# Sample rows of w_out in two column halves, a new order of w_out's first sums, and layer norm's affine steps behind the next tile's first sum

## The chip, the cores and the metric

One Trainium2 chip, 8 of its cores, each with its own engines: PE (TensorE, the matrix engine), VectorE (DVE in the rows), ScalarE (ACT), GpSimd (POOL) and SyncE (SP), and the DMA engines. All eight run the same program on different data and exchange nothing. The metric is the device time in microseconds of the slowest core, lower is better.

## The reference, cut to what matters

One layer of a streaming encoder. Core b has prompt stream b (2048 rows of 2048) and two sample streams (32 rows each, 64 together).

```python
z = jnp.einsum('btd,de->bte', x, w_in) + b_in
q, k, v, g_attn, x_lru, g_lru = jnp.split(z, SPLIT_POINTS, axis=-1)
...
u = jnp.concatenate([o_attn.astype(x.dtype) * jax.nn.silu(g_attn),
                     h.astype(x.dtype) * jax.nn.silu(g_lru)], axis=-1)
y = _layer_norm(DEEPNORM_ALPHA * x + jnp.einsum('bte,ed->btd', u, w_out), ln_g, ln_b)
```

o_attn is attention over a band of keys (16 query heads, 4 key heads), h a gated linear recurrence (LRU) along the rows, behind a convolution of width 4. Layer norm takes mean and variance over the 2048 columns of a row and then multiplies by ln_g and adds ln_b.

## The kernel before

A core does its rows in two passes of 1024 prompt rows; pass 1 has the 64 sample rows as well (1088 columns of the transposed input `xT`). Within a pass:

- *Blocks of w_in.* 34 blocks of 128 output columns (x, K, g, q, a by their kind, `BLOCKS`), 16 matmuls deep (contraction 2048), in two or three groups of up to 512 rows, at L523. Each group is one bank of PSUM; three banks (0 to 2) go round. ScalarE moves each group out (`group`, L775 to L800), VectorE and ScalarE do convolution, gates and scan. V is made with `xT` as the weights (`v_tile`, L536), a tile of 128 rows at a time; the sample rows are a ninth tile, one stream after the other (L541).
- *Attention.* Units of 64 queries by 8 heads: scores (S, L617), exponentials on ScalarE (E), transposes of the probabilities (T, L642), values (V, L668) and the transpose of the result (O, `o_turn`, L681). Which step stands where between the blocks is a table of letters (`HALVES`), which is unchanged; in both passes it ends with T, O, V, O: the last unit's values and then its turn.
- *w_out.* y = u @ w_out for tiles of 128 rows (8 in pass 0, 9 in pass 1, the ninth with the 64 sample rows). Tile t and column group cg (512 columns) are summed in bank 4 (t mod 2) + cg, 16 matmuls (L689): 8 over the LRU rows (`woB`), 8 over the attention rows (`woA`). The first two tiles do their LRU halves first, since `woA`, which lies over the LRU's buffers, is loaded only when these are free. VectorE adds alpha x to each sum (L1173), takes the mean (L1178, L1181); ScalarE squares the tile (L899, written into the four banks of that tile, so that they are free for tile t+2 only after it) and takes the root (L902); VectorE takes the reciprocal (L1186) and does two affine steps, (y - mean) * ln_g (L1156) and * 1/std + ln_b (L1161), called the tail. SP stores the tile and then loads x's rows of tile t+4 into the same one of four buffers `yy`. SP runs its list in order: a load that waits for a store holds the next store back.
- *Between the passes* ScalarE, GpSimd and SP wait until all y tiles of pass 0 are stored, as q, the gate weights, the biases and K's last group lie over `yy` (L775 is the first such write).

Each engine's order is written out by hand with semaphores. The tail of tile t-1 stands behind the mean of tile t:

```python
if t >= 1:
    tail(t - 1)
e.wait_ge(yrt_a.sem, k + 1)
n = rs_d.on(e.reciprocal(out=lnst[0:nr, yb, 7:8], in_=lnst[0:nr, yb, 7:8]))
```

In pass 1 the states (h and the last convolution inputs) are transposed by `states` (L699) into banks 6 and 7 ahead of w_out, and SP's first load of y waits for that.

## Time and profile before

| | |
|---|---|
| runs | 946.94, 947.53, 947.53 us; median 947.53 |
| the profiled execution | 948.46 us; its slowest core's span 947.4 us |
| spans of the cores | 942.8, 944.8, 940.5, 944.8, 942.3, 946.0, 946.4, 947.4 us |
| mean granted clock of TensorE | 0.986 to 0.989 |
| busy on the slowest core | PE 888.9 us (94%), VectorE 574.0, ScalarE 522.9, GpSimd 71.4 |
| PE at L523 (w_in) | 2528 matmuls, 465.5 us |
| PE at L689 (w_out) | 1088 matmuls, 256.6 us |

The span runs from the first to the last instruction of a core, and the profiled time lies 1.06 us above the slowest one. All rows are of that core (7). Busy time of PE counts the pipeline's full length of a matmul (379 ns for 512 columns), while matmuls in a row start every 216 ns; so the timeline, which merges a row of equal instructions into one line with start, length and count, tells more than the mean. A number in brackets is the time for which the engine stood idle before, with what ended it by the semaphores.

### The profile page before, as it was taken

To read this page: it belongs to the slowest core of one execution; us is meant where nothing else is said; L and a number is where in the kernel's file an instruction comes from. 1 tells how busy PE (TensorE), PEld (TensorE's weight loads), DVE (VectorE), ACT (ScalarE), POOL (GpSimd) and SP (SyncE) were. 2 spreads that over 40 slices of the span, in tenths; PEclk is the share of its full clock that TensorE was granted. 3 is DMA by queue.
4 is the path that set the end of the run, shared out by engine and by line. 5 is a ranking of instruction groups with operands and counts; after the bars stand their busy time and mean duration, and the time that the engine had idled before them with its cause. 6 is when DMAs were issued, how large, how long until landed. Compare 5 with 4: busy or idle time off the path is not lost.

```text
span 947.4 us, 17336 instructions; the slowest of 8 cores (940.5 to 947.4 us)
## 1 busy us (share of the span) xinstructions
PE 888.9 (94%) x5928; PEld 480.6 (51%) x5928; DVE 574.0 (61%) x1082; ACT 522.9 (55%) x886; POOL 71.4 (8%) x137
## 2 busy tenths in 40 slices
PE   4789999999999989999989999999999997999993
...
DMA packets 27069, 103.06 MB, mean 109 GB/s; under 512 B 4188, under 2 KB 7388, under 8 KB 20648
## 3 DMA queue, kind: packets, MB, share of 16 engines
...
q14 instruction: 35, 0.29, 0.1%
...
## 4 chain that ended last, share of the span: by engine, by line
PE 76%; DVE 7%; DMA 6%; issue 5%; ACT 4%; POOL 2%; DVEq 0%; ACTq 0%; POOLq 0%; SPq 0%
PE p_PS L523 38%; PE p_PS L689 25%; DMA s_wb<-win 5%; PE p_PS L642 3%; PE p_PS L536 3%; PE p_PS L668 2%; PE p_PS L617 2%; PE p_PS L580 1%; ACT s_P L857 1%; DMA yp<-s_yy 1%; DVE s_yy L1156 1%; PE p_PS L681 1%; POOL s_w L1203 1%; POOL s_xT L1200 1%; DVE s_gA L921 1%
## 5 line engine op out<-in xcount | busy, mean ns | idle before, releaser
L523 PE MATMUL p_PS<-s_xT,s_wb 128*128 128x512 bf16 (+2 forms) x2528 | 465.5, 340 | 7.2 <-DMA s_wb<-win 3.4
L523 PEld LDWEIGHTS p_PS<-s_xT,s_wb 128*128 128x128 bf16 x2528 | 239.7, 98 | 198.0 <-issue 13.4
L899 ACT ACTIVATE p_PS<-s_yy,s_lnst 128x2048 f32<-128x2048 f32 (+1 forms) x17 | 33.5, 1972 | 216.0 <-DVE s_lnst L1181 216.0
L689 PE MATMUL p_PS<-s_woB,s_uT 128*128 128x512 bf16 (+1 forms) x544 | 130.4, 388 | 4.3 <-ACT p_PS L899 4.3
L689 PE MATMUL p_PS<-s_woA,s_uT 128*128 128x512 bf16 (+1 forms) x544 | 126.2, 379 | 0.0
L1173 DVE SCALAR_TENSOR_TENSOR s_yy<-s_yy,p_PS 128x512 f32<-128x512 f32 (+1 forms) x68 | 44.9, 683 | 115.2 <-PE p_PS L689 100.2
L857 ACT ACTIVATE s_P<-s_ssc,s_negm 128x193 bf16<-128x193 f32 (+3 forms) x272 | 100.3, 449 | 9.2 <-DVE s_osb L1056 8.8
L689 PEld LDWEIGHTS p_PS<-s_woB,s_uT 128*128 128x128 bf16 (+1 forms) x544 | 54.4, 100 | 71.8 <-issue 11.3
L689 PEld LDWEIGHTS p_PS<-s_woA,s_uT 128*128 128x128 bf16 (+1 forms) x544 | 53.6, 99 | 63.8
L1196 POOL DMA_DIRECT2D s_wb<-win x62 | 33.0, 542 | 654.7 <-PE p_PS L523 643.3
L913 DVE SCALAR_TENSOR_TENSOR s_gbuf<-s_tA,s_gbuf 128x512 f32<-128x512 f32 (+2 forms) x40 | 23.8, 598 | 91.7 <-ACT s_gbuf L800 91.3
L868 ACT COPY s_PTs<-p_PS 128x1024 bf16<-128x1024 bf16 x68 | 68.7, 1011 | 9.2 <-PE p_PS L642 8.8
L1034 DVE TENSOR_TENSOR s_ssc<-p_PS,s_bias 128x768 f32<-128x768 f32 (+2 forms) x68 | 62.5, 919 | 10.0 <-PE p_PS L617 9.9
L1039 DVE TENSOR_REDUCE s_nmx<-s_ssc 128x4 f32<-128x768 f32 (+2 forms) x68 | 62.7, 922 | 7.7 <-DVE s_ssc L1034 0.9
L966 DVE SCALAR_TENSOR_TENSOR s_xc<-s_xl,s_cst,s_xc 128x1024 f32<-128x1024 f32 (+1 forms) x48 | 63.3, 1318 | 3.4
L798 ACT ACTIVATE s_tA<-p_PS,s_bth 128x512 f32<-128x512 f32 (+2 forms) x80 | 48.7, 608 | 25.7 <-PE p_PS L523 22.1
L642 PE MATMUL p_PS<-s_identb,s_P 128*128 128x128 bf16 (+1 forms) x528 | 48.3, 222 | 0.8 <-ACT s_P L857 0.7
L506 PE MATMUL p_PS<-s_xT,s_w 128*128 128x512 bf16 x128 | 31.8, 393 | 18.1 <-DMA s_xT<-xt 18.0
L791 ACT ACTIVATE s_xl<-p_PS,s_cst 128x512 f32<-128x512 f32 (+1 forms) x32 | 19.7, 625 | 50.8 <-PE p_PS L506 40.9
L642 PEld LDWEIGHTS p_PS<-s_identb,s_P 128*128 128x128 bf16 (+1 forms) x528 | 34.2, 103 | 16.4 <-issue 2.5
L1161 DVE SCALAR_TENSOR_TENSOR s_yy<-s_yy,s_lnst,s_lnb 128x2048 f32<-128x2048 f32 (+2 forms) x19 | 40.2, 2125 | 3.1 <-DVE s_yy L1156 3.1
L1156 DVE SCALAR_TENSOR_TENSOR s_yy<-s_yy,s_lnst,s_lng 128x2048 f32<-128x2048 f32 (+1 forms) x17 | 39.8, 2341 | 3.6 <-DMA s_lnb<-lnb 3.6
...
## 6 DMA issues: line engine op xcount, KB each, us to landing
...
```

The source lines that it names most:

```text
L523: ins = e.matmul(PS[:, b, 0:hi - lo], lhsT=wpart(p, i, k), rhs=xT[:, k, lo:hi], start=(k == 0), stop=(k == 15))
L642: ins = e.transpose(pt[r0:r1, col + w * 128:col + (w + 1) * 128], P[:, u % 2, w, k0:k0 + r1 - r0], identb[:])
L689: ins = e.matmul(PS[0:nr, b, :], lhsT=uT[:, k, t * 128:t * 128 + nr], rhs=rhs, start=(k == 8), stop=(k == 7))
L798: t_a.on(e.activation(out=tA[s % 2][:, 0:hi - lo], in_=src, func=AF.Tanh, bias=bih, scale=0.5))
L857: ins = e.activation(out=P[:, u % 2, w, ko_:ko_ + nk + 1], in_=ssc[:, u % 2, w, ko_:ko_ + nk + 1], func=AF.Exp, scale=0.125, bias=negm[:, ...
L868: pc_a.on(e.copy(out=PTs[:, u % 2, :], in_=PS[:, 5, :].bitcast(BF16)))
L966: lr_d.on(e.scalar_tensor_tensor(out=xc[:, 0:w], in0=xl[:, i:i + w], scalar=cw[:, c, i:i + 1], in1=xc[:, 0:w], op0=ALU.mult, op1=ALU.add))
L1034: k = tt_d.on(e.tensor_tensor(out=here.rearrange("p (h a) k -> p h a k", h=2), in0=PS[:, 3:5, 0:384].rearrange("p h (a k) -> p h a k", a=2 ...
L1039: k = tt_d.on(e.tensor_reduce(out=nmx[:, u % 2, :], in_=here, axis=AX.X, op=ALU.max, negate=True))
L1156: n = tail_d.on(e.scalar_tensor_tensor(out=yy[0:nr, yb, :], in0=yy[0:nr, yb, :], scalar=lnst[0:nr, yb, 5:6], in1=lng[0:nr, :], op0=ALU.add ...
L1161: tail_d.on(e.scalar_tensor_tensor(out=yy[0:nr, yb, lo:hi], in0=yy[0:nr, yb, lo:hi], scalar=lnst[0:nr, yb, 7:8], in1=lnb[0:nr, lo:hi], op0 ...
L1173: n = yev_d.on(e.scalar_tensor_tensor(out=part, in0=part, scalar=ALPHA, in1=PS[0:nr, (t % 2) * 4 + cg, :], op0=ALU.mult, op1=ALU.add, accu ...
```

## The change

Five edits:

1. PE does the LRU halves of tile 0 (all four column groups) ahead of the last unit's turn, and in pass 1 ahead of the states, and then those of tile 1. SP's first y load, which waits for the states, moves with them.
2. The attention halves of tiles 0 and 1 are done in the order of `FIRST_TILES` (tile, column group) instead of column group by column group with both tiles each.
3. VectorE does reciprocal and affine steps of tile t-1 behind the first of tile t's four sums. Tile 0's stay behind tile 1's mean. The last tile of pass 0 does its first affine step ahead of its root, into another buffer (`y_from`), and the second in four parts of 512 columns with a store each.
4. V's sample tile holds both streams' 64 rows at once: one group of 16 matmuls instead of two; `Vn` and its staging are laid out to match.
5. The sample rows of w_out: the column groups 0 and 2 are summed in one bank, on PSUM partitions 0 to 63 and 64 to 127, then 1 and 3 in another, the two alternating matmul by matmul (`y_samples`). So 128 partitions hold two halves of 64 rows. The halves' partial sums and squares are added by a matmul of one column with a folding matrix (`fold`), the affine steps run on 1024 columns with ln_g and ln_b in halves (`lnh`), into a buffer of its own, and four stores take it out. `fold` and `lnh` are new inputs, loaded into `xT`'s place once that is free.

The diff, without the allocations and the inputs:

```diff
+FIRST_TILES = [(0, 0), (0, 1), (1, 0), (0, 2), (1, 1), (0, 3), (1, 2), (1, 3)]
...
-                for s in range(2):
-                    for k in range(16):
-                        ins = e.matmul(PS[0:NS, b, s * 256:(s + 1) * 256],
-                                       lhsT=xT[:, k, NPP + s * NS:NPP + (s + 1) * NS], rhs=wv[:, k, :],
-                                       start=(k == 0), stop=(k == 15))
+                for k in range(16):
+                    ins = e.matmul(PS[0:2 * NS, b, 0:256], lhsT=xT[:, k, NPP:NCOL], rhs=wv[:, k, :], start=(k == 0),
+                                   stop=(k == 15))
...
+            for q in range(2):
+                bank_wait(q)
+                for k in list(range(8, 16)) + list(range(8)):
+                    for h in range(2):
+                        cg = 2 * h + q
+                        rhs = woA[:, cg, k, :] if k < 8 else woB[:, k - 8, cg * 512:(cg + 1) * 512]
+                        ins = e.matmul(PS[64 * h:64 * h + 64, q, :], lhsT=uT[:, k, NPP:NCOL], rhs=rhs, start=(k == 8),
+                                       stop=(k == 7))
+                y_mm.on(ins)
+
+            e.wait_ge(fold_in.sem, 48)
+            for i, (bank, done) in enumerate(((4, ymu_d), (5, ysq_a))):
+                bank_wait(bank)
+                e.wait_ge(done.sem, 1 if i == 0 else 17)
+                yf_mm.on(e.matmul(PS[:, bank, 0:1], lhsT=fold[:], rhs=lnst[:, 0, 4 + 2 * i:5 + 2 * i], start=True, stop=True))
...
             e.wait_ge(lr_d.sem, NLD * 8 * (p + 1))
-            if p == 1:
-                states()
             e.wait_ge(woB_in.sem, 16 * 4)
             for t in range(2):
                 for cg in range(4):
                     bank_wait(4 * t + cg)
                     y_part(p, t, cg, list(range(8, 16)))
+                if t == 0:
+                    o_turn(p, nun - 1)
+                    if p == 1:
+                        states()
...
-            for cg in range(4):
+            for t, cg in FIRST_TILES:
                 e.wait_ge(woA_in[cg].sem, 16 * (p + 1))
-                for t in range(2):
-                    y_part(p, t, cg, list(range(8)))
-            for t in range(2, NTILE[p]):
+                y_part(p, t, cg, list(range(8)))
...
+                    if t > 1 and cg == 0:
+                        scale(t - 1)
+                        centre(t - 1)
+                        shift(t - 1)
...
-                if t >= 1:
-                    tail(t - 1)
...
+            if p == 0:
+                e.wait_ge(mu_d.sem, 2 * 8)
+                centre(7)
+                scale(7)
+                shift(7)
+            else:
...
+                    if q == 0:
+                        scale(7)
+                        centre(7)
+                        shift(7)
+                e.wait_ge(yev_d.sem, n)
+                ymu_d.on(e.tensor_reduce(out=lnst[:, 0, 4:5], in_=lnst[:, 0, 0:2], axis=AX.X, op=ALU.add, negate=True))
+                e.wait_ge(yf_mm.sem, 1)
+                n = mu_d.on(e.tensor_scalar(out=lnst[:, 0, 5:6], in0=PS[:, 4, 0:1], scalar1=1.0 / D, scalar2=None,
+                                            op0=ALU.mult))
```

(`scale` is the reciprocal, `centre` and `shift` are the first and the second affine step.)

How instructions move, at three places. Names are those of the code; a row is a run of equal instructions, with its line, which differs between the two files (L689 becomes L697, L681 becomes L689, L699 becomes L725).

PE at the start of w_out in pass 1 (`s_osb` is the last unit's result, `s_outst` the states), before:

```order
L642 MATMUL p_PS<-s_identb,s_P 128x128 x4
L642 MATMUL p_PS<-s_identb,s_P 32x128 x4
L681 MATMUL p_PS<-s_identb,s_osb 128x128 x2
L668 MATMUL p_PS<-s_Vc,s_PTs 128x65 x4
L668 MATMUL p_PS<-s_Vn,s_PTs 128x65 x4
L681 MATMUL p_PS<-s_identb,s_osb 128x128 x2
L699 MATMUL p_PS<-s_identf,s_outst 12x128 x8
L689 MATMUL p_PS<-s_woB,s_uT 128x512 x64
L689 MATMUL p_PS<-s_woA,s_uT 128x512 x64
L689 MATMUL p_PS<-s_woB,s_uT 128x512 x8
```

and now:

```order
L650 MATMUL p_PS<-s_identb,s_P 128x128 x4
L650 MATMUL p_PS<-s_identb,s_P 32x128 x4
L689 MATMUL p_PS<-s_identb,s_osb 128x128 x2
L676 MATMUL p_PS<-s_Vc,s_PTs 128x65 x4
L676 MATMUL p_PS<-s_Vn,s_PTs 128x65 x4
L697 MATMUL p_PS<-s_woB,s_uT 128x512 x32
L689 MATMUL p_PS<-s_identb,s_osb 128x128 x2
L725 MATMUL p_PS<-s_identf,s_outst 12x128 x8
L697 MATMUL p_PS<-s_woB,s_uT 128x512 x32
L697 MATMUL p_PS<-s_woA,s_uT 128x512 x64
L697 MATMUL p_PS<-s_woB,s_uT 128x512 x8
```

The turn and the transposes of the states stand behind the first 32 of the 64 matmuls over the LRU rows.

VectorE at the end of pass 0, from the sums of tile 7 on (four moves, the mean, two affine steps of a tile; `s_xl` is padding for the next pass), before:

```order
L1173 SCALAR_TENSOR_TENSOR s_yy,s_lnst<-s_yy,p_PS 128x512 x4
L957 COPY s_xl<-s_convst 128x3
L959 COPY s_xl<-s_cst 128x2x3
L1178 TENSOR_REDUCE s_lnst<-s_lnst 128x1
L1181 TENSOR_SCALAR s_lnst<-s_lnst 128x1
L1156 SCALAR_TENSOR_TENSOR s_yy<-s_yy,s_lnst,s_lng 128x2048
L1161 SCALAR_TENSOR_TENSOR s_yy<-s_yy,s_lnst,s_lnb 128x2048
L1186 RECIPROCAL s_lnst<-s_lnst 128x1
L1156 SCALAR_TENSOR_TENSOR s_yy<-s_yy,s_lnst,s_lng 128x2048
L1161 SCALAR_TENSOR_TENSOR s_yy<-s_yy,s_lnst,s_lnb 128x1024 x2
```

and now:

```order
L1220 SCALAR_TENSOR_TENSOR s_yy,s_lnst<-s_yy,p_PS 128x512
L1191 RECIPROCAL s_lnst<-s_lnst 128x1
L1199 SCALAR_TENSOR_TENSOR s_yy<-s_yy,s_lnst,s_lng 128x2048
L1208 SCALAR_TENSOR_TENSOR s_yy<-s_yy,s_lnst,s_lnb 128x2048
L1220 SCALAR_TENSOR_TENSOR s_yy,s_lnst<-s_yy,p_PS 128x512 x3
L993 COPY s_xl<-s_convst 128x3
L995 COPY s_xl<-s_cst 128x2x3
L1229 TENSOR_REDUCE s_lnst<-s_lnst 128x1
L1232 TENSOR_SCALAR s_lnst<-s_lnst 128x1
L1199 SCALAR_TENSOR_TENSOR s_yy<-s_yy,s_lnst,s_lng 128x2048
L1191 RECIPROCAL s_lnst<-s_lnst 128x1
L1208 SCALAR_TENSOR_TENSOR s_yy<-s_yy,s_lnst,s_lnb 128x512 x4
```

Tile 6's reciprocal and affine steps stand between the first and the other three moves of tile 7, where before they stood behind its mean; tile 7's second affine step is in four parts.

VectorE at the end, from the sample tile on, before:

```order
L1173 SCALAR_TENSOR_TENSOR s_yy,s_lnst<-s_yy,p_PS 64x512 x4
L1178 TENSOR_REDUCE s_lnst<-s_lnst 64x1
L1181 TENSOR_SCALAR s_lnst<-s_lnst 64x1
L1156 SCALAR_TENSOR_TENSOR s_yy<-s_yy,s_lnst,s_lng 128x2048
L1161 SCALAR_TENSOR_TENSOR s_yy<-s_yy,s_lnst,s_lnb 128x2048
L1186 RECIPROCAL s_lnst<-s_lnst 64x1
L1156 SCALAR_TENSOR_TENSOR s_yy<-s_yy,s_lnst,s_lng 64x2048
L1161 SCALAR_TENSOR_TENSOR s_yy<-s_yy,s_lnst,s_lnb 64x1024 x2
```

and now, from tile 7's mean on:

```order
L1229 TENSOR_REDUCE s_lnst<-s_lnst 128x1
L1232 TENSOR_SCALAR s_lnst<-s_lnst 128x1
L1248 SCALAR_TENSOR_TENSOR s_yy,s_lnst<-s_yy,p_PS 128x512
L1191 RECIPROCAL s_lnst<-s_lnst 128x1
L1199 SCALAR_TENSOR_TENSOR s_yy<-s_yy,s_lnst,s_lng 128x2048
L1208 SCALAR_TENSOR_TENSOR s_yy<-s_yy,s_lnst,s_lnb 128x2048
L1248 SCALAR_TENSOR_TENSOR s_yy,s_lnst<-s_yy,p_PS 128x512
L1255 TENSOR_REDUCE s_lnst<-s_lnst 128x1
L1257 TENSOR_SCALAR s_lnst<-p_PS 128x1
L1261 SCALAR_TENSOR_TENSOR s_ysm<-s_yy,s_lnst,s_lnh 128x1024
L1264 RECIPROCAL s_lnst<-s_lnst 128x1
L1268 SCALAR_TENSOR_TENSOR s_ysm<-s_ysm,s_lnst,s_lnh 128x512 x2
```

The sample tile has two moves instead of four; tile 7's affine steps stand between them; the mean now comes by way of PSUM (L1257), and the affine steps have 1024 columns on 128 partitions instead of 2048 on 64.

## Rows read from the trace of the kernel before

**Rows 1.** Windows: busy us (and instructions) of each engine, granted clock, DMA.

```profile
core 7: us, PE busy (x) PEld busy (x) DVE busy (x) ACT busy (x) POOL busy (x), PEclk, DMA share, GB/s
338.00:343.50 5.50, 5.50 (x15) 1.95 (x16) 0.56 (x3) 0.00 (x0) 5.50 (x12) 0.51 1.01 168
473.50:490.00 16.50, 12.68 (x78) 7.26 (x78) 1.61 (x3) 10.21 (x18) 5.15 (x9) 1.00 0.89 157
545.00:600.00 55.00, 54.90 (x480) 34.80 (x481) 41.78 (x85) 42.45 (x82) 2.65 (x5) 1.00 0.29 51
804.40:807.80 3.40, 3.40 (x10) 1.25 (x9) 1.28 (x2) 0.00 (x0) 0.00 (x0) 0.52 1.03 171
```

**Rows 2.** Timeline, pass 0, start of w_out: start us, us, engine, line, operation, [idle before].

```profile
335.45 0.51 PE L668 MATMUL p_PS<-s_V,s_PTs 128*128 128x65 bf16 x8
338.00 0.37 PE L681 MATMUL p_PS<-s_identb,s_osb 128*128 128x128 bf16 x2 [2.04 <-DVE s_osb L1056]
...
338.55 0.29 DVE L1070 TENSOR_TENSOR s_uT<-p_PS,s_uT 128x256 bf16<-128x256 bf16 x1 [0.80 <-PE p_PS L681]
...
370.56 1.89 PE L689 MATMUL p_PS<-s_woB,s_uT 128*128 128x512 bf16 x8 [1.93 <-ACT p_PS L899]
```

**Rows 3.** Timeline of PE, pass 1, start of w_out.

```profile
799.71 0.29 PE L668 MATMUL p_PS<-s_Vn,s_PTs 32*128 32x65 bf16 x4
801.63 0.37 PE L681 MATMUL p_PS<-s_identb,s_osb 128*128 128x128 bf16 x2 [1.63 <-DVE s_osb L1056]
802.69 1.87 PE L699 MATMUL p_PS<-s_identf,s_outst 128*12 128x128 f32 x8 [0.69 <-DVE s_uT L1070]
...
836.11 1.89 PE L689 MATMUL p_PS<-s_woB,s_uT 128*128 128x512 bf16 x8 [2.33 <-ACT p_PS L899]
```

**Rows 4.** Timeline at the seam from pass 0 to pass 1, PE and ScalarE.

```profile
453.43 20.11 PE L523 MATMUL p_PS<-s_xT,s_wb 128*128 128x512 bf16 x128
...
457.46 0.67 ACT L791 ACTIVATE s_xl<-p_PS,s_cst 128x512 f32<-128x512 f32 x1
473.95 0.42 ACT L775 ACTIVATE s_kf<-p_PS,s_cst 128x192 f32<-128x192 f32 x1 [7.21 <-DMA yp<-s_yy]
```

**Rows 5.** Timeline of the end: the sample rows of w_out.

```profile
919.08 1.91 PE L689 MATMUL p_PS<-s_woB,s_uT 128*64 128x512 bf16 x8
...
934.53 1.97 ACT L899 ACTIVATE p_PS<-s_yy,s_lnst 64x2048 f32<-64x2048 f32 x1 [11.43 <-DVE s_lnst L1181]
...
939.16 2.32 DVE L1156 SCALAR_TENSOR_TENSOR s_yy<-s_yy,s_lnst,s_lng 64x2048 f32<-64x2048 f32 x1
941.66 2.47 DVE L1161 SCALAR_TENSOR_TENSOR s_yy<-s_yy,s_lnst,s_lnb 64x1024 f32<-64x1024 f32 x2 [0.17 <-DVE s_yy L1156]
```

**Rows 6.** Timeline of SP's queue: a load in pass 0, lng in pass 1.

```profile
440.80 0.33 SPq L1282 DMA_DIRECT2D s_yy<-xp  x1
...
827.74 0.33 SPq L1294 DMA_DIRECT2D s_lng<-lng  x1
```

**Rows 7.** Timeline of VectorE, w_out of pass 0.

```profile
378.96 2.35 DVE L1156 SCALAR_TENSOR_TENSOR s_yy<-s_yy,s_lnst,s_lng 128x2048 f32<-128x2048 f32 x1 [3.57 <-DMA s_lnb<-lnb]
...
438.49 0.69 DVE L1173 SCALAR_TENSOR_TENSOR s_yy<-s_yy,p_PS 128x512 f32<-128x512 f32 x1 [4.83 <-DMA s_yy<-xp]
...
450.28 0.69 DVE L1173 SCALAR_TENSOR_TENSOR s_yy<-s_yy,p_PS 128x512 f32<-128x512 f32 x1 [3.89 <-PE p_PS L689]
```

**Rows 8.** Timeline, V's sample tile: PE and VectorE.

```profile
541.03 3.67 PE L541 MATMUL p_PS<-s_wv,s_xT 128*32 128x256 bf16 x32
...
544.80 0.68 DVE L938 TENSOR_TENSOR s_vsts<-p_PS,s_bv 32x512 f32<-32x512 f32 x1
```

**Rows 9.** Timeline of PE and its weight loads, one unit of scores; a group of the page.

```profile
133.59 0.14 PEld L617 LDWEIGHTS p_PS<-s_KT,s_QT 64*64 64x64 bf16 x8
133.60 0.36 PE L617 MATMUL p_PS<-s_KT,s_QT 64*64 64x192 bf16 x8
133.89 0.29 PE L681 MATMUL p_PS<-s_identb,s_osb 128*128 128x128 bf16 x2
...
L689 PEld LDWEIGHTS p_PS<-s_woA,s_uT 128*128 128x128 bf16 (+1 forms) x544 | 53.6, 99 | 63.8
```

More of the change, by code:

```diff
@@ L299, in build @@
     bias_d = din("bias", [128, 8 * 192]); ident_d = din("ident", [128, 128])
+    fold_d = din("fold", [128, 128]); lnh_d = din("lnh", [2, 128, D // 2])
     yp = dout("yp", [SEQ, D]); ys = dout("ys", [2 * NS, D])
@@ L318, in build @@
     uT = sb("uT", [128, 16, NCOL], BF16)
+    xT_at = place["at"]
     xT = sb("xT", [128, 16, NCOL], BF16)
+    lnh = sb("lnh", [128, 2, D // 2], F32, at=xT_at)
+    ysm = sb("ysm", [128, D // 2], F32, at=xT_at + 8192)
+    fold = sb("fold", [128, 128], F32, at=xT_at + 12288)
     woB_at = place["at"]
@@ L704, in prog_pe @@
             nun = len(UNITS[p])
-            for st in STEPS[p]:
+            assert STEPS[p][-1] == ("O", nun - 1)
+            for st in STEPS[p][:-1]:
                 kind = st[0]
@@ L892, in prog_act @@
                     o_move(p, st[1])
-            for t in range(NTILE[p]):
+            for t in range(8):
                 nr, yb, k = rows_of(p, t), t % 4, 8 * p + t
@@ L1150, in prog_dve, with scale, centre @@
                 ost_d.on(e.tensor_copy(out=ost[:, 512:1024], in_=PS[0:12, 7, :]))
-            def tail(t):
+            def scale(t):
+                nr, yb, k = rows_of(p, t), t % 4, 8 * p + t
+                e.wait_ge(yrt_a.sem, k + 1)
+                rs_d.on(e.reciprocal(out=lnst[0:nr, yb, 7:8], in_=lnst[0:nr, yb, 7:8]))
+            def centre(t):
                 nr, yb, k = rows_of(p, t), t % 4, 8 * p + t
@@ L1297, in prog_sp @@
             xr_load(3)
-            for t in range(NTILE[p]):
+            for t in range(8):
                 parts = store_parts(p, t)
@@ L1312, in prog_sp @@
                     e.wait_ge(y_out[t % 4].sem, 16 * (p * STORES[t % 4] + t // 4 + 1))
-                    xr_load(t + 4)
+                    if t + 4 < 8:
+                        xr_load(t + 4)
+                    else:
+                        for h in range(2):
+                            xr_in[0].on(e.dma_start(out=yy[64 * h:64 * h + 64, 0, 0:D // 2],
+                                                    in_=xs[:, h * D // 2:(h + 1) * D // 2]), 16)
+                        e.wait_ge(ip_done.sem, PL.ip_end[1])
+                        fold_in.on(e.dma_start(out=fold[:], in_=fold_d), 16)
+                        for i in range(2):
+                            fold_in.on(e.dma_start(out=lnh[:, i, :], in_=lnh_d[i]), 16)
+            if p == 1:
+                for q, (lo, hi) in enumerate(store_parts(1, 8)):
+                    e.wait_ge(tail_d.sem, TAILS[15] + q + 2)
+                    for h in range(2):
+                        y_out[0].on(e.dma_start(out=ys[:, h * D // 2 + lo:h * D // 2 + hi],
+                                                in_=ysm[64 * h:64 * h + 64, lo:hi]), 16)
         e.wait_ge(st_out.sem, 16 * 6)
@@ L1424 @@
     ident = np.eye(128, dtype=np.float32)
+    fold = np.tile(np.eye(64, dtype=np.float32), (2, 2))
+    lnh = np.ascontiguousarray(np.stack([np.repeat(f(v)[0].reshape(2, D // 2), 64, axis=0) for v in (ln_g, ln_b)]))
     if "nc" not in _NC_CACHE:
@@ L1442 @@
             "win": win, "w4": w4, "wv": wv, "wouta": wouta, "woutb": woutb, "bv": bvt, "cst": cst, "wg": wgt, "lng": lngt,
-            "lnb": lnbt, "bias": bias, "ident": ident,
+            "lnb": lnbt, "bias": bias, "ident": ident, "fold": fold, "lnh": lnh,
         })
```

95 lines of the change are left out of this document (66 added, 29 removed).

## The prediction

> **What bounds the kernel now.** I read the windows first, for where the matrix engine (PE) is not busy; then the timeline of each such place; then the queues of SP, VectorE and ScalarE there. PE is the bound: from 545 to 600 us it is busy for 54.90 of 55.00 us [rows 1]. Its losses sit at four seams, where w_out begins and ends in each pass.
>
> - *w_out begins, pass 0.* After the last values (335.45) PE waits 2.04 us for VectorE before it turns the last unit, and only then starts w_out, behind 338.37 [rows 2]. The granted clock of 338.0 to 343.5 is 0.51, the lower of its two levels (1.2 of 2.4 GHz); PE had idled before it fell [rows 1]. At 370.56 PE has waited 1.93 us for ScalarE's squares of tile 0 to release bank 0 [rows 2].
> - *w_out begins, pass 1.* The same: 1.63 us before the last turn, 0.69 us before the eight state transposes, 1.87 us for those, and 2.33 us for the squares at 836.11 [rows 3].
> - *w_out ends, pass 0.* PE goes straight on at 453.43, but ScalarE can't move K0's last group until the outputs are stored (7.21 us of waiting, at 473.95), and PE waits behind it: busy 12.68 of 16.50 us from 473.5 to 490, so 3.82 us lost [rows 1, 4].
> - *w_out ends, pass 1.* The sample rows take 64 matmuls on half the array, from 919.08, 0.216 us each; then come squares, two affine steps on 64 rows and the stores. VectorE starts the sample tile's first affine step only at 939.16, since tile 7's stand before it, and ends at 944.13 [rows 5]. The span ends 3.3 us later.
>
> The sum is made against the profiled execution, 948.46 us; the median of the shown runs is 0.93 us lower, and I take that off at the end.
>
> **Edit 1: y's first four LRU sums ahead of the last turn (and of the states).** They need only the LRU rows, which are ready. Pass 1: PE starts w_out at 800.0, right after the last values [rows 3], with the clock still up. A low stretch of 3.4 us (804.4 to 807.8 had clock 0.52 [rows 1]) I leave in; on dense work it costs 1.7 us, but the transposes no longer run in it [rows 3]. I put 32 matmuls to 808.6, the turn 0.3, the 0.69 wait (bank 6 must be emptied before the states), the transposes about 1.0 at full clock, 32 matmuls 6.9: the attention rows of w_out start at 817.5 instead of 819.79, 2.3 us gained. The same sum in pass 0 gives 351.8 instead of 354.65. The bounds are 1.5 (clock as before) and 3.5 (no low stretch). SP's first y load waits for the transposes and goes out 6 us later, beside the w_out loads; it took 16 us before, so lands about 826, when three sums of tile 0 are done; VectorE catches up in three moves of 0.69.
>
> **Edit 2: order of the first eight groups.** Tile 0 ends after six groups instead of seven, so its squares start one group (8 x 0.216 = 1.73 us) sooner: a stall of 1.93 becomes 0.2, one of 2.33 becomes 0.6. But the fourth w_out column group is now wanted after five groups, not six. SP's queue shows when it lands, as the load of lng waits for it: 827.74 in pass 1 [rows 6], and wanted at 817.5 + 5 x 1.73 = 826.1. That eats 0 to 1.5. Edits 1 and 2 in pass 1 together: 2.3 + 1.7 - 0.2 = **3.8 us** (1.5 to 5).
>
> **Edit 3: affine steps behind the next tile's first sum.** In steady state each tile costs VectorE some 8.3 us of PE's 13.8, so it is free there. In pass 0 it is not. There y tiles are late because their loads are: the first affine step waits for lnb until 378.96, its store goes out behind it, and each later load waits in SP's queue for a store, each store behind the load before; the load of tile 6 holds VectorE for 4.83 us at 438.49, and that of tile 7 is issued at 440.80 [rows 6, 7]. None of these times hangs on PE, so they stay. VectorE moves tile 7's sums back to back from 450.28 [rows 7]; the row names PE, but PE had the first of them 7 us before, so what came then was the load. Now the affine steps of tile 6 (5.1 us) stand between the first sum and the other three. Tile 7: first sum 450.3, affine to 455.95, three sums to 457.85, mean 458.5, squares (1.97) and root to 461.2. Only then does ScalarE move x0's first group, until 461.95, where before it began at 457.46 [rows 4]. PE, 2.5 us early at the end of tile 7 (edits 1 and 2, less 1 us lost to late squares of tile 2), has done x0 by 458.5 (16 matmuls each of 512, 256 and 320 columns, 7.4 us), and K0 needs that bank: **a new stall of about 3.4 us**. K0 starts at 461.95 against 460.8 before. So pass 0's gain is gone, and 1.15 us more.
>
> It is given back behind it. Tile 7's second affine step comes in four parts; the last ends at about 464.0, the stores land at some 470.5 (467 to 473) instead of 473.9, and ScalarE's wait costs PE nothing: of the 3.82 us lost from 473.5 to 490, I count 3.75 gone. Pass 0 and the seam together: 3.75 - 1.15 = **2.6 us** (-1, if the clock falls in the new stall; 6, if tile 7's load comes with PE and nothing stalls).
>
> **Edit 4: the sample rows of V in one group.** 32 matmuls of 256 columns, 3.67 us [rows 8], become 16: 1.8 us less. VectorE is busy up to 544.8, where it takes this tile [rows 8], and its two moves shrink by 0.4 us; if it set the pace, 0.4 would be left. PE has no idle behind it, so I take **1.5 us**. It and the earlier gains carry to 800 us, as PE is the bound there.
>
> **Edit 5: sample rows in two column halves.** As many matmuls (64), two by two on columns 0-63 and 64-127. Do they overlap? The scores are the nearest: eight matmuls of 64x64 tiles, 192 columns each, start at 133.60, and the next turn at 133.89 [rows 9]. One after another they need 8 x 192 / 2.4 = 0.64 us, overlapped by rows alone 0.32; 0.29 asks for overlap by columns too. So a pair costs about 0.22, all 32 pairs 7.1 us instead of 13.9.
>
> The Trainium skill (TensorE: Matmul & The Clock Gate, Part 3: Packing small matmuls) says that a weight load overlaps running matmuls only where the row group differs. By it these tiles, which share all rows, would show every load. In the trace eight loads of the scores take 0.14 us in all [rows 9], and w_out's full loads hide behind matmuls of the same rows; the trace disagrees.
>
> The end, from tile 7's last sum (T, 919.15, where the sample rows begin [rows 5]): first half summed T+3.6; VectorE moves it to 4.45, tile 7's affine 4.5 to 9.4, moves the second half (ready at 7.1) by 10.1, adds by 10.4. The halves' sums go through PE: VectorE to PE and back took 0.80 [rows 2], with fp32 I take 1.0. Squares on 1024 columns 1.2 (half of 1.97), the fold again 0.9, root, reciprocal, two moves of 512 by T+15.7, four stores, end T+19.1. Before, 947.4 - 919.15 = T+28.25. **9.1 us** (8 to 9.6). The new loads (fold, lnh, 1.1 MB) go out 40 us before they are needed.
>
> **Sum.** 2.6 + 1.5 + 3.8 + 9.1 = 17.0: 948.46 - 17.0 = 931.5, and against the median 930.5.
>
> **Rivals.**
> - *Column halves run one after another.* Then the sums end at T+13.9, the second is moved at once, the end is T+23.7: 4.6 us worse, 935. For it: in the scores the two column tiles read the same keys, here different weights. Against: the 0.29 us. Chance 0.12.
> - *Weight loads show.* A pair costs 0.22 + 0.10 (mean load 99 ns [rows 9]): 3.2 us more on PE. VectorE, busy with tile 7, hides half: 932. Chance 0.08.
> - *Tile 7's load comes early.* No new stall at K0: 3.4 us better, 927. Chance 0.12.
> - *Slower.* The store-load chain of pass 0 sets the pace. Squares now end some 10 us after a load lands, not 5. PE passes by as long as tile 6's load lands within 1.5 us of where it does (438.25 + 10.3 = 448.6, x0 starts at 451.1); each us beyond 2.5 is one lost. It decides against the change from some 19 us later, 458. The loads' waits, 4.83 at most here, are far from it; 955. Chance 0.02.
> - *Nothing comes of it*, each gain eaten by its own new wait (columns serial, clock down in K0's stall, stores as late as before): 946 or more. Chance 0.02.
>
> The forecast itself: 0.64. The range reaches from 926.5 (no stall at K0) to 936.5 (serial columns, and the clock fallen once more). A measurement of this kernel can tell 0.2%, 1.9 us. Faster by more: 0.96; within: 0.02; slower: 0.02.
>
> **What would show it.** PE idle for 3 to 4 us between x0 and K0 of pass 1, ended by ScalarE; PE idle under 1 us before tile 2 of each w_out; no wait before the last turn; the 64 sample matmuls in about 7 us, with starts in pairs; VectorE moving the second half only behind tile 7's affine; some 12 us from there to the end. Wrong is the forecast if those 64 take 13.8 us, if K0 waits for nothing or for over 5 us, or if w_out's fourth columns hold PE for over 2 us.

## The result, and the profile after

The changed kernel takes 930.51 us (median of 4 runs, 928.87 to 931.29) against 947.53: a ratio of 0.982, 95% interval 0.9804 to 0.9835. Its profiled execution takes 930.82 us, with a span of 929.8 on core 6. All times and ratios here are of executions in which no group of cores ran at a lower granted clock than the rest; turn_first, below, had none such, so it has no time, and only its cores at the full clock are read.

The first thing to see is the list of cores of the changed kernel:

```profile
core 0: 928.4 us, clock 0.991
core 1: 922.0 us, clock 0.992
core 2: 928.2 us, clock 0.991
core 3: 922.7 us, clock 0.993
core 4: 928.0 us, clock 0.992
core 5: 920.6 us, clock 0.994
core 6: 929.8 us, clock 0.991
core 7: 921.7 us, clock 0.992
```

They fall into two groups 6 us apart, one core of each pair of neighbours (0/1, 2/3, 4/5, 6/7) in each. The stretches below are differences between starts of instructions in the two traces, in us (the last values are the last matmul of the values): the slowest core of before (7) and of after (6), and the medians of all eight. Each core's times count from its own first instruction.

| stretch | before, core 7 | after, core 6 | medians before, after |
|---|---|---|---|
| start to last values of pass 0 | 335.8 | 333.8 | 333.9, 333.6 |
| to x0 of pass 1 (w_out, pass 0) | 117.7 | 113.9 | 117.4, 113.7 |
| x0 to the second block's start (x, K, gate, first q) | 34.8 | 35.0 | 34.1, 32.0 |
| to the last values of pass 1 | 311.6 | 310.1 | 311.6, 310.1 |
| to the first sample matmul (w_out, pass 1) | 119.3 | 117.8 | 119.4, 115.2 |
| to the end | 28.3 | 19.2 | 28.3, 19.1 |

**w_out begins, pass 0.** Timeline of PE, core 6, changed kernel (start us, us, engine, line, operation, count, [idle before <-releaser]); it answers to [rows 2]:

```profile
333.32 0.70 PE L676 MATMUL p_PS<-s_V,s_PTs 128*128 128x65 bf16 x8
333.96 8.32 PE L697 MATMUL p_PS<-s_woB,s_uT 128*128 128x512 bf16 x32
342.12 0.28 PE L689 MATMUL p_PS<-s_identb,s_osb 128*128 128x128 bf16 x2
...
358.90 5.34 PE L697 MATMUL p_PS<-s_woA,s_uT 128*128 128x512 bf16 x24 [0.96 <-DMA s_woA<-wouta]
364.45 1.89 PE L697 MATMUL p_PS<-s_woB,s_uT 128*128 128x512 bf16 x8 [0.20 <-ACT p_PS L930]
```

PE goes from the values straight into w_out, the turn (342.12) waits for nothing, and the squares hold tile 2 for 0.20 us (1.93 in [rows 2]). From the row of the last values to tile 2 it is 31.1 us instead of 35.1.

**w_out begins, pass 1.** The same view, against [rows 3], and below it the windows of core 6 and of its neighbour 7:

```profile
792.71 0.29 PE L676 MATMUL p_PS<-s_Vn,s_PTs 32*128 32x65 bf16 x4
792.94 7.08 PE L697 MATMUL p_PS<-s_woB,s_uT 128*128 128x512 bf16 x32
799.86 0.28 PE L689 MATMUL p_PS<-s_identb,s_osb 128*128 128x128 bf16 x2
800.78 1.03 PE L725 MATMUL p_PS<-s_identf,s_outst 128*12 128x128 f32 x8 [0.65 <-DVE s_uT L1106]
801.65 7.07 PE L697 MATMUL p_PS<-s_woB,s_uT 128*128 128x512 bf16 x32
808.56 8.80 PE L697 MATMUL p_PS<-s_woA,s_uT 128*128 128x512 bf16 x40
820.59 7.03 PE L697 MATMUL p_PS<-s_woA,s_uT 128*128 128x512 bf16 x24 [3.23 <-DMA s_woA<-wouta]
```

```profile
core 6: us, PE busy (x) PEld busy (x) DVE busy (x) ACT busy (x) POOL busy (x), PEclk, DMA share, GB/s
800.00:820.00 20.00, 16.70 (x83) 7.70 (x80) 3.39 (x9) 0.00 (x0) 0.00 (x0) 1.00 1.00 199
821.20:824.60 3.40, 3.40 (x9) 1.21 (x8) 0.56 (x1) 0.00 (x0) 0.00 (x0) 0.50 0.90 210
```

```profile
core 7: us, PE busy (x) PEld busy (x) DVE busy (x) ACT busy (x) POOL busy (x), PEclk, DMA share, GB/s
800.00:820.00 20.00, 19.39 (x90) 8.62 (x89) 5.41 (x18) 2.35 (x3) 0.00 (x0) 1.00 0.99 271
```

The attention rows of w_out start 15.6 us after w_out does. But five groups of eight later PE stands 3.23 us for w_out's fourth column group, and after that idle time the granted clock is 0.50, the lower level, so 24 matmuls take 7.03 us where the same 24 took 5.34 in pass 0. That is 4.9 us lost. Core 7 loses none of it: from 800 to 820 us of its own span all its DMA engines are as busy (0.99 against 1.00) and move 271 GB/s against 199. Its fourth group is there by 810.4, that of core 6 at 820.5. Of these 10 us, 5.0 are core 6's own lateness, since its last values come at 792.8 and core 7's at 787.8, lost at the end of pass 0 and at the seam; from the last values the group takes 27.7 us on core 6, 22.6 on core 7, and took 27.4 on core 7 of before. SP issues lng behind it, and shows the two times (against 827.74 in [rows 6]), first core 6, then core 7:

```profile
820.51 0.33 SPq L1375 DMA_DIRECT2D s_lng<-lng  x1
```

```profile
810.50 0.33 SPq L1375 DMA_DIRECT2D s_lng<-lng  x1
```

**The seam.** Core 6, VectorE, PE and ScalarE, against [rows 4, 7]:

```profile
444.30 0.69 DVE L1220 SCALAR_TENSOR_TENSOR s_yy<-s_yy,p_PS 128x512 f32<-128x512 f32 x1 [1.78 <-DMA s_yy<-xp]
...
447.74 7.54 PE L533 MATMUL p_PS<-s_xT,s_wb 128*128 128x512 bf16 x48
455.89 12.73 PE L533 MATMUL p_PS<-s_xT,s_wb 128*128 128x512 bf16 x80 [0.62 <-ACT s_xl L822]
468.84 0.42 ACT L806 ACTIVATE s_kf<-p_PS,s_cst 128x192 f32<-128x192 f32 x1 [7.01 <-DMA yp<-s_yy]
469.98 2.33 PE L533 MATMUL p_PS<-s_xT,s_wb 128*128 128x320 bf16 x16 [1.34 <-ACT s_KTs L808]
473.54 2.75 PE L533 MATMUL p_PS<-s_xT,s_wb 128*128 128x512 bf16 x12 [1.23 <-ACT s_gbuf L831]
```

Tile 7's load has landed 3.6 us before PE reaches x0 (447.74), so K0 (455.89) waits 0.62 us only. ScalarE still waits 7.01 us for the stores, and PE behind it twice.

**The end.** PE, its weight loads and VectorE of core 6, against [rows 5]:

```profile
910.61 1.92 PE L710 MATMUL p_PS<-s_woB,s_uT 128*64 128x512 bf16 x16
912.15 1.62 PEld L710 LDWEIGHTS p_PS<-s_woA,s_uT 128*64 128x64 bf16 x16
912.36 1.89 PE L710 MATMUL p_PS<-s_woA,s_uT 128*64 128x512 bf16 x16
...
914.37 0.69 DVE L1248 SCALAR_TENSOR_TENSOR s_yy<-s_yy,p_PS 128x512 f32<-128x512 f32 x1 [2.36 <-PE p_PS L710]
915.06 2.33 DVE L1199 SCALAR_TENSOR_TENSOR s_yy<-s_yy,s_lnst,s_lng 128x2048 f32<-128x2048 f32 x1
...
919.85 0.68 DVE L1248 SCALAR_TENSOR_TENSOR s_yy<-s_yy,p_PS 128x512 f32<-128x512 f32 x1
920.94 0.56 PE L718 MATMUL p_PS<-s_lnst,s_fold 128*128 128x1 f32 x2 [3.23 <-DVE s_lnst L1255]
```

Sixteen matmuls start in 1.75 us where [rows 5] has eight in about that time: each pair costs 0.22. The rest is as the sum had it: first half moved at 914.37, tile 7's affine (915.06, then the second step), second half at 919.85, its sum through PE at 920.94.

### The profile page after: what moved, and what is told of

Same layout as the page of the kernel before. It is cut to its first block, busy times and chain, and to the rows that moved or that the text cites. A ratio compares the mean times of both kernels' runs of the same rounds, so it can differ in the third digit from the quotient of the medians.

```text
span 929.8 us, 17331 instructions; the slowest of 8 cores (920.6 to 929.8 us)
## 1 busy us (share of the span) xinstructions
PE 878.0 (94%) x5916; PEld 475.5 (51%) x5916; DVE 570.6 (61%) x1080; ACT 521.5 (56%) x886; POOL 71.4 (8%) x137
## 4 chain that ended last, share of the span: by engine, by line
PE 62%; DMA 18%; DVE 7%; issue 5%; ACT 5%; POOL 2%; DVEq 0%; SPq 0%; ACTq 0%; POOLq 0%
PE p_PS L533 40%; PE p_PS L697 10%; DMA yp<-s_yy 6%; DMA s_woA<-wouta 5%; DMA s_wb<-win 4%; PE p_PS L650 3%; PE p_PS L546 3%; PE p_PS L676 2%; DMA s_lnb<-lnb 2%; PE p_PS L625 2%; PE p_PS L588 1%; ACT s_P L888 1%; DVE s_yy L1199 1%; DMA s_yy<-xp 1%; POOL s_w L1284 1%
## 5 line engine op out<-in xcount | busy, mean ns | idle before, releaser
L930 ACT ACTIVATE p_PS<-s_yy,s_lnst 128x2048 f32<-128x2048 f32 x16 | 31.5, 1972 | 203.0 <-DVE s_lnst L1232 203.0
L697 PE MATMUL p_PS<-s_woA,s_uT 128*128 128x512 bf16 x512 | 120.7, 383 | 4.2 <-DMA s_woA<-wouta 4.2
L697 PE MATMUL p_PS<-s_woB,s_uT 128*128 128x512 bf16 x512 | 120.2, 382 | 0.5 <-ACT p_PS L930 0.5
L1220 DVE SCALAR_TENSOR_TENSOR s_yy<-s_yy,p_PS 128x512 f32<-128x512 f32 x64 | 42.3, 685 | 87.1 <-DMA s_yy<-xp 46.9
L697 PEld LDWEIGHTS p_PS<-s_woA,s_uT 128*128 128x128 bf16 x512 | 50.4, 99 | 66.3 <-issue 7.3
L697 PEld LDWEIGHTS p_PS<-s_woB,s_uT 128*128 128x128 bf16 x512 | 50.0, 98 | 61.8 <-issue 3.5
L516 PE MATMUL p_PS<-s_xT,s_w 128*128 128x512 bf16 x128 | 31.5, 391 | 19.1 <-DMA s_xT<-xt 18.9
L1199 DVE SCALAR_TENSOR_TENSOR s_yy<-s_yy,s_lnst,s_lng 128x2048 f32<-128x2048 f32 x16 | 37.4, 2336 | 10.3 <-DMA s_lnb<-lnb 10.1
L1208 DVE SCALAR_TENSOR_TENSOR s_yy<-s_yy,s_lnst,s_lnb 128x2048 f32<-128x2048 f32 (+1 forms) x19 | 38.0, 2014 | 2.8 <-DVE s_yy L1199 2.7
## 6 DMA issues: line engine op xcount, KB each, us to landing
s_yy<-xp SPq DMA_DIRECT2D x16, 1024.0 KB, 11.6
```

The source lines that it names most:

```text
L697: ins = e.matmul(PS[0:nr, b, :], lhsT=uT[:, k, t * 128:t * 128 + nr], rhs=rhs, start=(k == 8), stop=(k == 7))
L1199: tail_d.on(e.scalar_tensor_tensor(out=yy[0:nr, y_from(p, t), :], in0=yy[0:nr, yb, :], scalar=lnst[0:nr, yb, 5:6], in1=lng[0:nr, :], op0=A ...
L1208: tail_d.on(e.scalar_tensor_tensor(out=yy[0:nr, yf, lo:hi], in0=yy[0:nr, yf, lo:hi], scalar=lnst[0:nr, yb, 7:8], in1=lnb[0:nr, lo:hi], op0 ...
L1220: n = yev_d.on(e.scalar_tensor_tensor(out=part, in0=part, scalar=ALPHA, in1=PS[0:nr, (t % 2) * 4 + cg, :], op0=ALU.mult, op1=ALU.add, accu ...
```

## The experiments

Ratios are to the kernel before on the same chip. Their 95% intervals are 0.3 to 0.9% wide, or 3 to 8 us, so most readings below rest on stretches of the traces. "Tail" is the stretch from the first sample matmul to the end, the same on all eight cores to 0.6 us.

**serial_halves**: column halves one after another.

```diff
-                for k in list(range(8, 16)) + list(range(8)):
-                    for h in range(2):
+                for h in range(2):
+                    for k in list(range(8, 16)) + list(range(8)):
```

> The sample rows' 64 matmuls done half by half (32 on columns 0-63, then 32 on columns 64-127) instead of alternating; all else as changed. If the gain at the end rests on overlap of the two column halves: the 64 take 13.8 us instead of 7.1, the end from the first of them is 23.7 us instead of 19.2, and the kernel takes 4.6 us more than the changed one, 935.1. If the halves don't overlap in the changed kernel either, the time stays at 930.5.

Measured: 931.9 us, ratio 0.9855 (0.9821 to 0.9889); tail 21.5 us instead of 19.1 (medians). The overlap is real and is worth 2.4 us, not 4.6. The 64 matmuls' starts span 11.12 us (13.62 before, 6.72 as changed): PE overlaps the halves by itself where one ends and the next begins. Timeline of PE, core 6:

```profile
912.94 0.38 PE L710 MATMUL p_PS<-s_woA,s_uT 128*64 128x512 bf16 x1
912.97 0.38 PE L710 MATMUL p_PS<-s_woB,s_uT 128*64 128x512 bf16 x1
913.15 0.38 PE L710 MATMUL p_PS<-s_woA,s_uT 128*64 128x512 bf16 x1
```

The last matmuls of the first half (woA) and the first of the second (woB) start 0.03 us apart. Three such changes save 13.6 - 11.1 = 2.5 us, 0.8 each, about four matmuls. What delays the end is the first half's sum, 2.6 us later; the second is covered by tile 7's affine.

**affine_behind_mean**: the affine steps of tile t-1 again behind the mean of tile t, for every tile. What edit 3 did to the last tile of pass 0 (own buffer, four parts) stays.

```diff
-                    if t > 1 and cg == 0:
-                        scale(t - 1)
-                        centre(t - 1)
-                        shift(t - 1)
...
-                if t == 1:
+                if t >= 1:
```

> Edit 3 undone within the tile loop (reciprocal and affine steps of tile t-1 behind tile t's mean again), all else as changed. If it matters only at the two ends of w_out: in pass 0 the squares of tile 7 come 5 us sooner and the wait before K0 (0.6 us on the slowest core) goes; in pass 1 the affine steps of tile 6 fall behind tile 7's mean and push the sample rows' second half back by 2.9 us: 932.8. If instead edit 3 is what lets pass 0's stores end early, the wait at the seam grows by some 3 us too: 936.

Measured: 934.6 us, ratio 0.9874 (0.9839 to 0.991), 0.0054 or 5 us above the changed kernel's. The tail is 21.6, 2.4 us longer, and the stretch from K0 to the first q behind it 17.4 us instead of 14.8 (medians of eight): 2.6 more. From x0 to the second block it is 2.0 more (34.0 against 32.0), since the stall at K0 is gone. So both places have a part, 4.4 us together, and the second expectation was about right on the seam.

**tile6_behind_mean7**: only the step at the seam undone.

```diff
-                    if t > 1 and cg == 0:
+                    if t > 1 and cg == 0 and (p, t) != (0, 7):
...
-                if t == 1:
+                if t == 1 or (p, t) == (0, 7):
```

> As the changed kernel, but at the end of pass 0 the affine steps of tile 6 stand behind the mean of tile 7, not behind its first sum. It asks what the forecast's new stall at K0 is worth: in the changed kernel's trace PE waits 0.6 us there on core 6. Theory: the stall goes (at most 0.6 to 1 us on each core), but tile 7's stores leave no sooner, so ScalarE's waits at the first moves of K0 and g come as they are: 930 us, within 1 us of the changed kernel. Rival: with tile 6's steps out of the way tile 7's four sums are moved 5 us sooner, but its own affine steps and stores don't move, and the time is the same to 0.3 us. A third way: the squares' earlier end brings the four stores forward by 1 us or more, and PE's waits behind K0 (1.3 and 1.2 us) shrink too: 928.

Measured: 934.6 us, ratio 0.9847 (0.9834 to 0.986), 0.0027 or 2.6 us above the changed kernel's (0.9804 to 0.9835). All three expectations missed: the stall at K0 is gone on all cores, and the kernel is slower. VectorE, core 5, and ScalarE's hold on PE behind it:

```profile
452.43 0.69 DVE L1220 SCALAR_TENSOR_TENSOR s_yy<-s_yy,p_PS 128x512 f32<-128x512 f32 x1 [2.76 <-PE p_PS L697]
...
453.68 2.33 DVE L1199 SCALAR_TENSOR_TENSOR s_yy<-s_yy,s_lnst,s_lng 128x2048 f32<-128x2048 f32 x1
...
476.50 3.72 PE L533 MATMUL p_PS<-s_xT,s_wb 128*128 128x512 bf16 x17 [1.24 <-ACT s_gbuf L831]
```

VectorE waits 2.76 us for PE's last sum, and only then does tile 6's affine. Behind the first sum those 5 us fill that wait. Landings (medians of eight cores, us after tile 7's load has landed) tell the rest:

| kernel | tile 6's store | tile 7's last store | K0 to q |
|---|---|---|---|
| before | 18.3 | 27.3 | 17.1 |
| only_halves | 18.5 | 27.7 | 17.5 |
| affine_behind_mean | 15.6 | 24.3 | 17.4 |
| tile6_behind_mean7 | 14.5 | 23.4 | 17.0 |
| changed | 10.4 | 22.2 | 14.8 |

With tile 6's store landed 4 to 5 us sooner the last store lands 1.2 to 2.1 us sooner, and most cores lose nothing behind K0. How much of that is VectorE's earlier end and how much the stores' share of the DMA engines, these runs don't separate. In the other traces of kernels with the changed order at the seam K0 to q is 14.8 to 15.4 us (medians), against 17.0 here, and that shows the cost better than the time does: v_two_groups, below, came out 0.9 us slower still without any change at the seam. The row of only_halves says one thing more. That kernel has tile 7's second affine step in four parts, and its stores land no sooner than before's, so the four parts alone bring nothing that shows.

**old_order**: the first eight groups by column group again.

```diff
-FIRST_TILES = [(0, 0), (0, 1), (1, 0), (0, 2), (1, 1), (0, 3), (1, 2), (1, 3)]
+FIRST_TILES = [(0, 0), (1, 0), (0, 1), (1, 1), (0, 2), (1, 2), (0, 3), (1, 3)]
```

> Edit 2 undone (attention halves of tiles 0 and 1 column group by column group), all else as changed. If PE's order counts, tile 2 starts 1.7 us later in each pass: 932.2. If the fourth column group's landing L sets it, tile 2 starts at about L + 5.4 in both orders and the time stays within 0.5 us of 930.5.

Measured: 931.3 us, ratio 0.9842 (0.9799 to 0.9885); the interval spans the changed kernel's, so the time decides nothing. On all eight cores PE waits 2.4 us for the squares before tile 2 of pass 1, where the changed kernel's early cores wait 0.6. Core 1, which does not wait for the fourth group, and core 5 of the changed kernel:

```profile
820.45 2.65 PE L697 MATMUL p_PS<-s_woB,s_uT 128*128 128x512 bf16 x8 [2.35 <-ACT p_PS L930]
822.89 2.85 PE L697 MATMUL p_PS<-s_woA,s_uT 128*128 128x512 bf16 x8
```

```profile
818.62 1.89 PE L697 MATMUL p_PS<-s_woB,s_uT 128*128 128x512 bf16 x8 [0.61 <-ACT p_PS L930]
```

Behind the 2.35 us the clock is low (8 matmuls take 2.65 and 2.85 us instead of 1.89), which costs another 1.7 us. The same holds on the other three early cores: from the last values to the sample rows they take 116.7 or 118.4 us, the changed kernel's 113.3 or 115.0 where the clock at w_out's start was the same. A late core has both waits in part (core 5: 1.70 us for the fourth group, then 2.36 for the squares); these take 115.6 to 118.6 us, the changed kernel's 115.4 to 118.2. So edit 2 brings up to 3.4 us on the early cores, half of it clock, and nothing that shows on the late ones, which set the time.

**turn_first** and **turn_first_again** (the same kernel): the last turn and the states ahead of all of w_out.

```diff
-            for st in STEPS[p][:-1]:
+            for st in STEPS[p]:
...
+            if p == 1:
+                states()
...
-                if t == 0:
-                    o_turn(p, nun - 1)
-                    if p == 1:
-                        states()
```

> Edit 1 undone (last turn and states ahead of all of w_out), all else as changed. If PE's order sets when tile 2 of pass 1 starts, as forecast, it costs 2.3 us there and up to 1 in pass 0: 933. If on the slowest cores the landing of the fourth column group of w_out sets it (its wait was 3.2 us on core 6), edit 1 is worth nothing there and the time stays within 1 us: 931. On the odd cores, where that load is no wait, spans should grow by 3 us or more.

> The kernel with the last turn and the states ahead of all w_out sums as before the change, the rest as changed; its first run was disturbed and gave no time. In its undisturbed cores PE waits 1.6 and 0.7 us before the last turn and the states again, starts w_out 3.5 to 4.5 us later in pass 1 and 1.5 to 2.5 later in pass 0, but then waits for no column group (0.6 us for the squares alone), since the groups have landed by then. By my sum's 2.3 us a pass it would be slower by 2.3 to 4 us; if the column groups' landing sets the start of w_out's second half, it is slower by 1 us or less on the late cores, and so in the time.

No time. On the four cores that are read in each of the two traces PE waits 1.5 to 1.6 and 0.7 us as in [rows 3], and none waits for a column group. From the last values of pass 1 to the sample rows it is 116.5 to 117.6 us on these eight: the changed kernel has 113.3 to 115.0 on its early cores and 115.1 to 119.0 on its late ones (two traces). So on a late core edit 1 has brought PE sooner to a load that isn't there.

**load1_behind_wo3** and **load1_again** (the same kernel): in pass 1, tile 1's y load behind w_out's fourth group.

```diff
-            e.wait_ge(woA_in[2].sem, 16 * (p + 1))
+            e.wait_ge(woA_in[2 + p].sem, 16 * (p + 1))
             xr_load(1)
```

> As the changed kernel, but in pass 1 SP issues y's load of tile 1 behind w_out's fourth column group, not behind the third. In the changed kernel's trace one core of each pair of neighbours (0/1, 2/3, 4/5, 6/7) gets that group 8 to 10 us after the other, and PE of the late one waits for it: 3.8 us (core 0), 2.6 (core 2), 3.2 (core 6), with a low clock behind it (3.4 us, 1.7 us lost). My theory: the load of tile 1 shares the DMA engines with that group from 811 to 820 us; without it the 1 MB lands 2 to 3 us sooner, PE waits under 1 us and the clock stays up, so the late cores gain 3 to 5 us and the kernel takes 926 to 928 us. Rival: the other core of the pair takes what comes free (the pair moves some 470 GB/s in that stretch), the group lands less than 1 us sooner, and the time stays at 930 to 931.

> The kernel with tile 1's y load behind w_out's fourth column group, now beside the changed kernel. In its trace the late cores' wait for that group was 0 to 1.3 us (2.6 to 3.8 in the changed kernel) and the stretch from the last values to the sample rows at most 115.0 us (118.2). Theory: 2 to 3 us faster than the changed kernel on the same chip (ratio to it 0.997 to 0.998). Rival: the slowest core is then one that is slow for its pass 0, and the gain is under 1 us.

> The changed kernel once more, beside the three below, since the kernel before took 1.2 us more in the last set of runs than in the first. Expected: 0.982 of the kernel before; one core of each pair of neighbours waits 2 to 4 us for w_out's fourth column group in pass 1, the other does not wait; from the last values of pass 1 to the first sample matmul 113.3 to 115 us on the one and 115.5 to 118.5 on the other.

Measured: first 930.7 us, 0.981 (0.9797 to 0.9823), on a chip where the kernel before took 948.8; against the changed kernel's 0.982, on another chip, that shows no gain. Beside the changed kernel: 926.6 against 930.5 us, five executions each (926.1 to 928.3, and 927.8 to 931.3), or 0.979 (0.9766 to 0.9814) against 0.9826 (0.9799 to 0.9854). So it is some 3 to 4 us faster, and the best of all kernels here. A late core of load1_again, then one of changed_again:

```profile
809.94 8.80 PE L697 MATMUL p_PS<-s_woA,s_uT 128*128 128x512 bf16 x40
819.43 5.34 PE L697 MATMUL p_PS<-s_woA,s_uT 128*128 128x512 bf16 x24 [0.69 <-DMA s_woA<-wouta]
825.38 1.89 PE L697 MATMUL p_PS<-s_woB,s_uT 128*128 128x512 bf16 x8 [0.61 <-ACT p_PS L930]
```

```profile
807.09 8.80 PE L697 MATMUL p_PS<-s_woA,s_uT 128*128 128x512 bf16 x40
819.43 8.07 PE L697 MATMUL p_PS<-s_woA,s_uT 128*128 128x512 bf16 x24 [3.54 <-DMA s_woA<-wouta]
```

Between these two kernels, on the late cores the fourth group lands 6.3 to 8.8 us after the third, not 8.7 to 9.8. The longest wait for it falls from 3.5 to 0.7 us, no late core's clock falls behind it, and the longest stretch from the last values to the sample rows from 119.0 to 115.0. In load1_behind_wo3 that longest stretch is 115.0 us too. So the rival (the neighbour takes what comes free, the group lands less than 1 us sooner) does not fit: it lands 1.7 us sooner on the average of the late cores. Pass 0 was left as it was, and there late cores still wait up to 2.8 us for the group; what the same edit would bring there was not tried.

**v_two_groups** and **v_two_again** (the same kernel): the sample rows' values in two groups. Edit 4's new layout stays, so the second group writes PSUM partitions 32 to 63, where the kernel before wrote both to 0 to 31.

```diff
-                for k in range(16):
-                    ins = e.matmul(PS[0:2 * NS, b, 0:256], lhsT=xT[:, k, NPP:NCOL], ...
+                for s in range(2):
+                    for k in range(16):
+                        ins = e.matmul(PS[s * NS:(s + 1) * NS, b, 0:256], ...
```

> As the changed kernel, but the sample rows' values are again two groups of 16 matmuls on 32 rows instead of one on 64. If PE sets the pace there, as my sum had it (16 matmuls of 256 columns, 1.8 us, of which I took 1.5), the 32 matmuls take 3.7 us instead of 1.8 and the kernel is 1.5 to 1.8 us slower: 932.0 to 932.3 us. If VectorE sets the pace, 0.4 us slower or less: 931.

> The kernel with the sample rows' values in two groups, now beside the changed kernel. Its first timing was 0.4% above the changed kernel's ratio (some 3.7 us) where its trace shows 0.9 us more between the turn of the pass and the last values. If the price is 0.9 us, the two kernels differ by 0.9 us here too and the rest was another chip's loads; if it is 3 to 4 us again, one group of values brings more than its own matmuls, by moving w_out's start against the loads of w_out.

Measured: 935.5 us, 0.9859 (0.9846 to 0.9872) beside a kernel before of 948.8; beside the changed kernel 930.6 against 930.5 us, 0.9838 (0.9814 to 0.9862) against 0.9826. The stretch to the last values is 311.0 us instead of 310.1 in both traces (medians): 0.9 us. The 2 us and more of the first set did not come again; its trace has waits of 2.0 to 4.9 us for w_out's fourth group on cores 0, 3, 4 and 6, which points to the loads. A core of changed_again, and then of v_two_again:

```profile
536.38 1.93 PE L550 MATMUL p_PS<-s_wv,s_xT 128*64 128x256 bf16 x16
538.25 0.36 PE L625 MATMUL p_PS<-s_KT,s_QT 64*64 64x192 bf16 x8
...
544.76 0.36 PE L625 MATMUL p_PS<-s_KT,s_QT 64*64 64x192 bf16 x8 [0.23 <-DVE s_ssc L1070]
```

```profile
535.85 3.25 PE L551 MATMUL p_PS<-s_wv,s_xT 128*32 128x256 bf16 x32
539.02 0.36 PE L627 MATMUL p_PS<-s_KT,s_QT 64*64 64x192 bf16 x8
```

The one group takes 1.87 us up to the scores, the two take 3.18, and before it was 3.6 [rows 8]. So this run does not undo all of edit 4. Written to other partitions, the second group's first four matmuls start beside the first's last four, which saves 0.4 us, and VectorE's shorter moves (0.41 and 0.29 us against 0.68 and 0.42) stay as well. only_halves, below, has the same layout and the same 311.0 us, where the kernel before has 311.6. Edit 4 is then worth 1.5 us: 0.9 for the halved number of matmuls, as part of what they save goes back in a wait for VectorE (0.23), and 0.6 for the layout.

**only_halves**: edits 1 to 4 undone as in the runs above, edit 5 left. So the new layout of edit 4 stays too, and in edit 3 the last tile of pass 0 with its own buffer and four parts.

> Of the change only the sample rows' column halves with their fold (edit 5): the order of w_out's start, of the affine steps and of the values is as before. By my sum that is the 9.1 us at the end less what the affine steps' place is worth there (2.4 us in the trace with them behind the mean: from the first sample matmul to the end 21.6 instead of 19.2 us), so 6.7 us: 947.5 - 6.7 = 940.8 us. It leaves 10.3 us of the 17.0 to the other edits. If the late w_out groups take most of what those edits gain, as they do on the late cores, it comes out lower, at 937 to 939.

Measured: 942.2 us, ratio 0.9936 (0.992 to 0.9951), 6.1 us faster than before; tail 21.6 us (median), 6.7 shorter than 28.3, just as worked out. The stretches from the last values of pass 0 to the sample rows are those of before to 0.6 us (medians); the 0.6 is the layout's. Of edit 5's 9.1 us in my sum, 2.4 hang on edit 3.

## Why the forecast came out

930.5 was forecast and 930.51 measured, but that is partly luck: four terms were off and cancelled in part, and the slowest core changed.

- **The end: right, 9.1 forecast, 9.1 measured.** The halves overlap, no weight load shows, VectorE moves the second half only behind tile 7's affine, the end comes 19.16 us after T (forecast 19.1). The row on the scores [rows 9] was the right one to size it by. The rival of serial columns was mis-sized too: even run so they cost 2.4, not 4.6, since PE overlaps their ends. Sixteen loads of 64 columns for the same rows take 1.62 us in all, beside the matmuls; the Trainium skill's rule (TensorE: Matmul & The Clock Gate, Part 3: Packing small matmuls) that a load hides only behind matmuls of another row group is not borne out by this trace.
- **V tile: right, 1.5 forecast, 1.5 measured** (311.6 to 310.1, medians). Halving the matmuls is 0.9 of it, the new layout with VectorE's shorter moves 0.6.
- **Pass 0's w_out: 2.5 forecast, 3.7 measured** (medians). The turn and the squares went as worked out. The 2.5 was added up wrongly: the prediction's own terms, 354.65 - 351.8 = 2.85 and 1.73, less 1 us, are 3.6. Of that 1 us "lost to late squares of tile 2", 0.4 came on core 6, which has tile 2 4.0 us and x0 3.6 us sooner after the row of its last values than core 7 of before.
- **"A new stall of about 3.4 us" at K0: wrong, 0.6.** The chain load, affine, three sums, squares, first move was sized right (K0 starts 11.6 us after tile 7's first sum; forecast 11.65). What failed is the load's time. It does not hang on PE, as I said (109.7 us after the last values before, 109.1 after, medians), but I took it from core 7, where it was 114.3, the latest of eight. This was the rival of the early load, to which I gave 0.12.
- **"3.75 gone" of 3.82 behind K0: wrong on the slowest cores.** On core 6 the waits stay at 1.34 and 1.23 us, and K0 to q takes 17.7 us against 17.9; over eight cores it falls by 2.2 (17.1 to 14.8). I expected it from tile 7's four parts, and only_halves has these and gains nothing (17.5). I had written the place of tile 6's affine steps down as a cost at this seam; the two runs that undo it show it as what brings the gain, with tile 6's store landing 4 to 5 us sooner.
- **Pass 1's w_out: mis-sized by its wait.** PE reaches the attention rows sooner than forecast (15.6 us after w_out's start, forecast 17.5, the clock staying up on core 6), so it wants the fourth group sooner. The load itself came as forecast (27.7 us after the last values, 27.4 before). "That eats 0 to 1.5" was in fact 3.2 and 1.7 of low clock. Of 3.8 forecast, 1.5 is left on the slowest core and 4.2 is the median. The sum also put edit 2 at a wait of 1.7 us alone; old_order shows up to 3.4 us, as the longer wait can bring the low clock with it. I named over 2 us as what would make the forecast wrong, and there it was.
- **The slowest core.** 947.4 - 929.8 = 17.6 holds 2.0 us in which the change has no part: core 7 of before was 2.0 us later at the last values of pass 0 than core 6 of after, and the medians differ by 0.3. The forecast's 17.0 (2.6, 1.5, 3.8 and 9.1) met 3.6 (pass 0 and seam), 1.5, 1.5, 9.1 and these 2.0. The terms of the change are 15.6 of it. The other 0.6 between 17.6 and 17.0 is in the step from the profiled execution to the median, 0.93 us before and 0.3 after.

What stays open is why one core of a pair falls behind. In the changed kernel's two traces the late core's last values of pass 1 come 2 to 5 us behind its neighbour's, each on its own span, and then its groups take longer to load; which of the two is first is not shown. That the pair divides something is argued from 199 and 271 GB/s at full DMA share, and from there being one of each pair in three traces (cores 0, 2, 4, 6; then 1, 3, 4, 7; then 1, 3, 4, 6 of load1_again); no run separated the neighbours, and the traces do not show that their spans begin together.
